# Moving a third of the merge-gate projection into the prompt attention

## The chip, the cores and the metric

The kernel runs on one core of one Trainium2 chip. The metric is device time in microseconds (us) of one execution; the time given for a kernel is the median of its runs. TensorE is called PE in the rows, VectorE DVE, ScalarE ACT, GpSimd POOL and SyncE SP; SP mostly issues transfers.

## The reference, cut to what matters

One layer of a hybrid decoder runs three token mixers (sparse attention "nsa", mLSTM, forgetting attention "fox") over 1024 prompt tokens and 64 new tokens. All columns come from one projection, and the last 3072 of them are the merge gates:

```
z = x @ w_in + b_in                       # x: 1088 tokens x 1024; w_in: 1024 x 5528
(nq, nkv, ng, mq, mk, mv, mo, mi, mf, fq, fk, fv, ff, gm) = split(z)
merge = sigmoid(gm).reshape(B, L, 3, 1024)
...
proj = einsum('blmc,mcd->blmd', stack([o_nsa, o_ml, o_fox], axis=2), w_branch)
y = einsum('blmd,blmd->bld', merge, proj)  # the gates are needed here, after the mixers
out = y @ w_out
x = LayerNorm(alpha * x + out);  x = LayerNorm(alpha * x + moe(x))
```

Each of the mixers on the prompt is a masked softmax attention or a chunked linear one: scores from 128 queries against up to 1024 keys, exponentials, a weighted sum of values.

## The kernel before, in words

The program is a sequence of phases, each a block of five instruction streams (one per engine) that are written out by hand and tied by semaphores. Between phases stands a barrier of all engines. Every engine works its own stream strictly in the order in which the loops emit it, so an instruction that waits holds everything behind it on its engine.

**Projection** (`project`). The normalised tokens lie transposed in two parts, `x_hi` and `x_lo`, and each block of 128 output columns of `w_in` is split likewise: ACT copies `w_raw` to `w_hi` (L1288), DVE subtracts to give `w_lo` (L1380). A product is three matmuls a contraction block (hi.hi, hi.lo, lo.hi; L1255), 24 for eight blocks. There are 44 column blocks: 20 for the mixers, then 24 of merge gates. The 1088 tokens are cut in three chunks (`MCH`) of 364, 362 and 362, so a column block is three units of 24 matmuls, 132 units in all. ACT evacuates each (L1317 for gates), SP stores the gates to `gate_scratch` (L1187).

From unit 67 on, decode (the 64 new tokens) and the scans that the prompt needs run as side steps between the units: `STEPS` lists 52 of them, one a unit, and each engine has a generator that is advanced by `side.upto(u)`. The last step stores the new mLSTM states (L372 to L374), and POOL, having waited for these stores, loads what attention needs first: queries, keys and the slope table (L1486 to L1489).

**Prompt attention** (`attention`). There are 48 units: for each branch (`sel`, `win`, `fox`) 8 query tiles of 128 in a listed order, each for two pairs of heads. A unit on query tile i has nb key blocks: i + 1 of them, in `win` at most 5. The orders of the tiles give these nb, two units each: 4, 8, 1, 7, 2, 6, 3, 5 in sel; 5, 1, 5, 2, 5, 3, 5, 4 in win; 8, 1, 7, 2, 6, 3, 5, 4 in fox. All engines step through v = -2 .. 48:

```
PE:   scores(v+2); turn(v, groups 0,1); values(v-1); turn(v, groups 2..); misc(task of v)
DVE:  reciprocal(v); maxima(v+2); copies(v) [group 1]; outputs(v-1); misc
ACT:  copies(v) [groups 0,2,3,4]; exponentials(v+2); decays(v) if v < 8; misc
POOL: ratios(v); diagonal(v+3) in fox; mLSTM parts; add(v-3); causal(v) if v < 8
```

`scores` (L1679) is one or two chunks of up to 4 key blocks; DVE adds slopes or forget sums and takes maxima (L1800); ACT takes exponentials in place (L2005); `turn` transposes the 2 nb + 1 tiles of a unit in groups of four (L1697), which ACT and DVE copy out of PSUM (L1999, L1812); `values` multiplies by the values (L1713). The misc tasks (compressed blocks, mLSTM) fill steps -2 to 26.

**After it** come the merge (sigmoid of the stored gates, branch projections, L2112), the output projection, the router, the experts and the last LayerNorm.

## Time and profile before

| what | value |
|---|---|
| median of 3 runs | 1519.19 us (1518.12 to 1521.09) |
| span of the profiled execution, first to last instruction | 1512.9 us |
| PE busy | 1378.2 us (91% of the span) |
| DVE, ACT, POOL busy | 613.6, 491.9, 301.9 us |
| projection | up to 644.8 us |
| attention | 649.1 to 893.6 us |

The profiled execution has a span of 1512.9 us; no other time of its own is shown, so 1519.19 - 1512.9 = 6.3 us is taken as what a run has around the span. A PE row's "us" includes the drain of a matmul, so rows of PE overlap; the pace is read from start to start.

### The profile page before, as it was taken

To read this page: it belongs to the slowest core of one execution; us is meant where nothing else is said; L and a number is where in the kernel's file an instruction comes from. 1 tells how busy PE (TensorE), PEld (TensorE's weight loads), DVE (VectorE), ACT (ScalarE), POOL (GpSimd) and SP (SyncE) were. 2 spreads that over 40 slices of the span, in tenths; PEclk is the share of its full clock that TensorE was granted. 3 is DMA by queue.
4 is the path that set the end of the run, shared out by engine and by line. 5 is a ranking of instruction groups with operands and counts; after the bars stand their busy time and mean duration, and the time that the engine had idled before them with its cause. 6 is when DMAs were issued, how large, how long until landed. Compare 5 with 4: busy or idle time off the path is not lost. (4 is left out here: it accounts for less than half of the span.)

```text
span 1512.9 us, 23347 instructions
## 1 busy us (share of the span) xinstructions
PE 1378.2 (91%) x8773; PEld 1165.0 (77%) x8773; DVE 613.6 (41%) x1608; ACT 491.9 (33%) x920; POOL 301.9 (20%) x406
## 2 busy tenths in 40 slices
PE   5999999999999999978889879989985999999945
PEld 4999999999898889946665655668875888888812
DVE  6222212212323214044677547864563333333317
ACT  5422221222122321136455644320011434333233
POOL 5211150020102000003333200001043222323203
PEclk9999999999999999969999989989986999999977
DMA  7244393262625225780004037742126788888755
GB/s 210 71 155 146 124 243 116 59 182 70 185 64 158 70 64 73 191 228 15 1 2 161 23 102 257 238 155 74 63 75 180 254 281 269 279 275 255 264 203 201
DMA packets 188961, 228.28 MB, mean 151 GB/s; under 512 B 47607, under 2 KB 157303, under 8 KB 187487
## 3 DMA queue, kind: packets, MB, share of 16 engines
q1 hardware_dynamic: 176270, 186.25, 40.6%
q0 software_dynamic: 12592, 40.71, 8.5%
q8 instruction: 63, 1.03, 0.3%
q14 instruction: 36, 0.29, 0.1%
HBM read 167.89 MB, written 60.19 MB: 151 GB/s over the span
## 5 line engine op out<-in xcount | busy, mean ns | idle before, releaser
L1255 PE MATMUL psum<-proj_x_hi,proj_w_hi 128*128 128x362 f32 (+1 forms) x1056 | 356.8, 338 | 1.5 <-POOL proj_x_lo L1461 0.8
L1255 PE MATMUL psum<-proj_x_hi,proj_w_lo 128*128 128x362 f32 (+1 forms) x1056 | 346.3, 328 | 0.0
L1255 PE MATMUL psum<-proj_x_lo,proj_w_hi 128*128 128x362 f32 (+1 forms) x1056 | 346.3, 328 | 0.0
L1255 PEld LDWEIGHTS psum<-proj_x_hi,proj_w_hi 128*128 128x128 f32 x1056 | 199.2, 189 | 8.3 <-issue 2.2
L1255 PEld LDWEIGHTS psum<-proj_x_lo,proj_w_hi 128*128 128x128 f32 x1056 | 199.5, 189 | 0.0
L1255 PEld LDWEIGHTS psum<-proj_x_hi,proj_w_lo 128*128 128x128 f32 x1056 | 199.0, 188 | 0.0
L1380 DVE TENSOR_TENSOR proj_w_lo<-proj_w_raw,proj_w_hi 128x1024 fp32r<-128x1024 f32 x44 | 54.0, 1227 | 271.4 <-ACT proj_w_hi L1288 271.3
L1317 ACT ACTIVATE proj_sig<-psum,proj_bias 128x362 f32<-128x362 f32 (+1 forms) x72 | 40.2, 563 | 238.6 <-PE psum L1255 229.0
L2112 PE MATMUL psum<-branches_t,merge_branch_w 128*128 128x362 f32 (+1 forms) x288 | 91.2, 480 | 8.1 <-DMA merge_branch_w<-in_w_branch 8.1
L2617 PEld LDWEIGHTS psum<-moe_xgt,expert_gate_w 128*128 128x128 f32 x512 | 85.0, 193 | 13.2 <-issue 13.2
L2617 PE MATMUL psum<-moe_xgt,expert_gate_w 128*128 128x192 f32 x512 | 91.9, 334 | 0.7 <-ACT moe_xgt L2661 0.7
L2112 PEld LDWEIGHTS psum<-branches_t,merge_branch_w 128*128 128x128 f32 x288 | 55.7, 195 | 43.2 <-DMA branches_t<-branch_scratch 9.4
L2617 PE MATMUL psum<-moe_xgt,expert_up_w 128*128 128x192 f32 x512 | 88.4, 326 | 0.0
L2617 PEld LDWEIGHTS psum<-moe_xgt,expert_up_w 128*128 128x128 f32 x512 | 84.1, 190 | 0.0
L1335 ACT ACTIVATE proj_feat<-psum,proj_bias 128x362 f32<-128x362 f32 (+1 forms) x51 | 28.5, 564 | 156.2 <-PE psum L1255 153.7
L2005 ACT ACTIVATE attn_scores<-attn_scores,attn_least 128x640 f32<-128x640 f32 (+7 forms) x96 | 71.1, 743 | 23.0 <-DVE attn_least L1800 22.7
L1697 PEld LDWEIGHTS psum<-const,attn_scores 128*128 128x128 f32 x408 | 45.9, 147 | 36.7 <-issue 18.7
L1999 ACT COPY attn_probs_t<-psum 128x512 f32<-128x512 f32 (+2 forms) x94 | 46.6, 511 | 81.2 <-PE psum L1697 81.1
L1697 PE MATMUL psum<-const,attn_scores 128*128 128x128 f32 x408 | 64.2, 294 | 7.7 <-ACT attn_probs_t L1999 6.8
L2574 POOL DMA_INDIRECT expert_rows<-moe_y_out,moe_idx_to x32 | 47.3, 1479 | 111.2 <-ACT moe_y_out L2679 106.4
L2707 DVE TENSOR_TENSOR moe_wd_lo<-expert_down_w,moe_wd_hi 128x2048 fp32r<-128x2048 f32 x16 | 36.7, 2292 | 69.9 <-ACT moe_wd_hi L2666 69.9
L2233 PE MATMUL psum<-mix_w_hi,y_hi 128*128 128x512 f32 (+1 forms) x144 | 59.0, 409 | 1.6 <-DVE mix_w_lo L2310 1.6
(465 smaller groups left out, 2184.6 us busy)
## 6 DMA issues: line engine op xcount, KB each, us to landing
proj_w_raw<-in_w_in SPq DMA_DIRECT2D x43, 512.0 KB, 5.0
expert_gate_w<-in_moe_w_gate SPq DMA_DIRECT2D x16, 1024.0 KB, 5.5
expert_up_w<-in_moe_w_up SPq DMA_DIRECT2D x16, 1024.0 KB, 11.0
expert_down_w<-in_moe_w_down SPq DMA_DIRECT2D x16, 1024.0 KB, 8.4
merge_sig<-gate_scratch SPq DMA_DIRECT2D x24, 544.0 KB, 3.9
gate_scratch<-proj_sig SPq DMA_DIRECT2D x48, 181.0 KB, 2.0
final_pair<-expert_rows SPq DMA_DIRECT2D x8, 1024.0 KB, 11.7
feature_scratch<-proj_feat SPq DMA_DIRECT2D x13, 512.0 KB, 3.0
```

Source lines behind the costliest of these rows:

```text
L1255: mm = nc.tensor.matmul(k.ps[u % RING][:, 0:w], b[wt][:, x % 2, kk, :], b[xx][:, kk, a0:a0 + w], start=(kk == 0 and i == 0), stop=(kk == K ...
L1317: nc.scalar.activation(b["sig"][:, nsig % SIG, 0:w], ps[:, 0:w], ACT.Identity, bias=b["bias"][:, x:x + 1]).then_inc(s["evac_done"], 1)
L1335: nc.scalar.activation(dst, ps[:, 0:w], ACT.Identity, bias=bias, scale=SCALE if kind in SCALED else 1.0).then_inc(s["evac_done"], 1)
L1380: nc.vector.tensor_tensor(b["w_lo"][:, x % 2], b["w_raw"][:, x % RAW], b["w_hi"][:, x % 2].bitcast(F32), ALU.subtract).then_inc(s["w_lo_do ...
L1697: mm = nc.tensor.transpose(k.ps[bank_of[u, g]][:, n % 4 * P:(n % 4 + 1) * P], src, k.c("ident"))
L1999: nc.scalar.copy(b["probs_t"][:, u % 2, t[0]:t[-1] + 1, :].rearrange("p n q -> p (n q)"), k.ps[bank_of[u, g]][:, 0:len(t) * P]).then_inc(s ...
L2005: nc.scalar.activation(row, row, ACT.Exp, bias=b["least"][:, u, npieces[u] - 1, e:e + 1], scale=-1.0, accum_out=b["sums"][:, u, e:e + 1]). ...
L2112: mm = nc.tensor.matmul(k.ps[u % 8][:, 0:w], b["branch_w"][:, g % RING, kk, :], br_all[:, 2 * m + kk, a0:a0 + w], start=(kk == 0), stop=(k ...
L2233: mm = nc.tensor.matmul(k.ps[2 * (t % 2) + half][0:r, :], y[yy][:, kk, t * P:t * P + r], b[ww][:, kk, half * 512:(half + 1) * 512], start= ...
L2574: nc.gpsimd.indirect_dma_start(k.y_dram, bass.IndirectOffsetOnAxis(ap=b["idx_to"][0:n, x, j:j + 1], axis=0), b["y_out"][0:n, x, j, :], Non ...
L2617: mm = nc.tensor.matmul(k.ps[fh][:, c0:c0 + CAP], wt[:, x, kk, fh * P:(fh + 1) * P], b["xgt"][:, x, kk, :], start=(kk == 0), stop=(kk == K ...
L2707: nc.vector.tensor_tensor(b["wd_lo"][:, x], ew["wd"][:, x], b["wd_hi"][:, x].bitcast(F32), ALU.subtract).then_inc(s["wd_lo_done"], 1)
```

## The change

The chunks of tokens become 384, 384 and 320. For the 24 gate blocks the projection makes only the first two; the third, the last 320 tokens (`LATE`), is made in the attention phase. Their `x_hi` and `x_lo` stay in SBUF. A gate block is done in two halves h of four contraction blocks, 48 halves of 12 matmuls of 320 columns: in step v, PE does half v + 1, four matmuls after the first chunk of scores, four after two groups of transposes, four at the end. SP loads the raw weights of a half again (256 KB), ACT copies them to `g_hi`, POOL subtracts to `g_lo`, and every second step ACT evacuates a sum and SP stores it. PSUM bank 7 holds the sum, so `values` has one bank where it had two. Side steps are placed by half units, one or two apart (three once), 79 half units from unit 66 on. Buffers are overlaid to make room, the mLSTM output is stored tile by tile, and the fox values are loaded with the other fox loads.

```diff
-MCH = [(0, 364), (364, 362), (726, 362)]
+MCH = [(0, 384), (384, 384), (768, 320)]
+LATE = 2
+LATE_AT, LATE_W = MCH[LATE]
...
+STEPS = ([("turn_cmp0", 2), ("turn_cmp1", 2), ("sums", 2), ("cmp0", 1), ("rows", 1), ("cmp1", 1), ("ends", 1), ("cmp2", 1), ("bounds", 1), ("cmp3", 2),
+          ("state0", 2), ("state1", 2), ("turn0_0", 2), ("state2", 2), ("turn1_0", 2), ("state3", 2), ("turn2_0", 1), ("turn3_0", 2)]
...
+         + [("out_1", 2), ("new_s", 1), ("new_g", 1), ("new_w", 2)] + [(f"up{x}", 2) for x in range(4)] + [("last", 1)])
+STEP_AT = {x: sum(n for _, n in STEPS[:i]) for i, (x, _) in enumerate(STEPS)}
+SIDE_FROM = 66
...
-        while self.next is not None and SIDE_FROM + STEP_AT[self.next] <= u:
+        while self.next is not None and 2 * SIDE_FROM + STEP_AT[self.next] <= half:
...
+    units = [(0, 0), (1, 0), (0, 1), (1, 1), (0, 2), (1, 2)] + [(x, n) for x in range(2, NZ) for n in range(3)] + [(x, n) for x in range(NZ, NB) for n in range(LATE)]
...
             for u, (x, n) in enumerate(units):
+                side.upto(2 * u)
...
-                side.upto(u)
+                side.upto(2 * u + 1)
...
+            def gate_weights(h):
+                g, k0 = h // 2, h % 2 * KH
+                dt, m = divmod(g, 3)
+                c0 = C_GM + m * D + dt * P
+                sp.dma_start(b["g_raw"][:, h % 2], io["w_in"][0].rearrange("(k p) n -> p k n", p=P)[:, k0:k0 + KH, c0:c0 + P]).then_inc(s[f"g_raw{h % 2}"], 16)
...
+            for v in range(-1, NU + 2):
+                if v >= 1 and v % 2 == 1 and v // 2 < NG:
+                    g = v // 2
+                    sp.wait_ge(s["g_evac"], g + 1)
+                    sp.dma_start(k.sig_dram[g][:, LATE_AT:T], b["g_sig"][:, g % 2, :]).then_inc(s[f"g_stored{g % 2}"], 16)
...
+                    if (kind, t) == ("ml_o", PT - 1):
+                        fox_loads()
...
+                h = v + 4
+                if 4 <= h < 2 * NG:
+                    sp.wait_ge(s["g_lo_done"], h - 1)
+                    gate_weights(h)
...
                     mm.then_inc(s["scores_mm"], 1)
+                    if c == 0:
+                        gate(u - 1, 0, 4)
+
+            def gate(h, m0, m1):
...
+                if m0 == 0:
+                    pe.wait_ge(s["g_lo_done"], h + 1)
+                    if h % 2 == 0 and h >= 2:
+                        pe.wait_ge(s["g_evac"], h // 2)
+                for m in range(m0, m1):
+                    j, i = divmod(m, 3)
+                    kk = h % 2 * KH + j
+                    wt, xx = (("g_hi", "x_hi"), ("g_hi", "x_lo"), ("g_lo", "x_hi"))[i]
+                    mm = nc.tensor.matmul(k.ps[7][:, 0:LATE_W], b[wt][:, h % 2, j, :], late[xx][:, kk, :], start=(kk == 0 and i == 0), stop=(kk == KD - 1 and i == 2))
...
-                if u >= 2:
-                    pe.wait_ge(s["out_done"], u - 1)
+                if u >= 1:
+                    pe.wait_ge(s["out_done"], u)
...
             for v in steps:
                 if v + 2 < NU:
                     scores(v + 2)
+                else:
+                    gate(v + 1, 0, 4)
                 if 0 <= v < NU:
                     turn(v, range(min(2, ngroups[v])))
+                gate(v + 1, 4, 8)
                 if v >= 1:
                     values(v - 1)
                 if 0 <= v < NU:
                     turn(v, range(2, ngroups[v]))
+                gate(v + 1, 8, 12)
...
+            def gate_low(h):
+                pool.wait_ge(s["g_hi_done"], h + 1)
+                nc.gpsimd.tensor_tensor(b["g_lo"][:, h % 2], b["g_raw"][:, h % 2], b["g_hi"][:, h % 2].bitcast(F32), ALU.subtract).then_inc(s["g_lo_done"], 1)
...
+                if 2 <= v + 2 < 2 * NG:
+                    gate_low(v + 2)
...
+            def gate_high(h):
+                act.wait_ge(s[f"g_raw{h % 2}"], 16 * (h // 2 + 1))
+                if h >= 2:
+                    act.wait_ge(s["g_mm"], h - 1)
+                nc.scalar.copy(b["g_hi"][:, h % 2], b["g_raw"][:, h % 2]).then_inc(s["g_hi_done"], 1)
...
             for v in steps:
+                if v >= 1 and v % 2 == 1 and v // 2 < NG:
+                    gate_out(v // 2)
                 if 0 <= v < NU:
                     copies(v)
...
                 if v in task_at:
                     misc(task_at[v])
+                if 2 <= v + 2 < 2 * NG:
+                    gate_high(v + 2)
```

## Rows read from the trace of the kernel before

**Rows 1.** The page: the span, and the first part's row of PE.
```profile
span 1512.9 us, 23347 instructions
...
PE 1378.2 (91%) x8773; PEld 1165.0 (77%) x8773; DVE 613.6 (41%) x1608; ACT 491.9 (33%) x920; POOL 301.9 (20%) x406
```

**Rows 2.** Windows: us, busy (count) PE PEld DVE ACT POOL, clock, DMA.
```profile
645.00:690.00 45.00, 34.14 (x205) 22.13 (x207) 19.49 (x52) 20.23 (x49) 3.97 (x9) 0.73 0.78 203
...
663.00:894.00 231.00, 203.49 (x1764) 140.17 (x1764) 144.55 (x615) 132.29 (x337) 66.25 (x136) 0.95 0.19 54
```

**Rows 3.** Timeline of PE: start, us, line; 362 columns, then 512.
```profile
303.37 0.33 PE L1255 MATMUL psum<-proj_x_hi,proj_w_hi 128*128 128x362 f32 x1
...
307.16 0.33 PE L1255 MATMUL psum<-proj_x_hi,proj_w_lo 128*128 128x362 f32 x1
...
1041.23 0.39 PE L2233 MATMUL psum<-mix_w_hi,y_hi 128*128 128x512 f32 x1
...
1046.50 0.39 PE L2233 MATMUL psum<-mix_w_lo,y_hi 128*128 128x512 f32 x1
```

**Rows 4.** Timeline, projection to attention: state stores, ahead loads, first scores and maximum.
```profile
593.28 0.61 SPq L372 DMA_DIRECT2D out_s_mlstm_c<-side_mem  x1
...
616.63 0.56 POOL L1489 DMA_DIRECT2D ahead_bias<-in_bias  x1
...
644.51 0.32 PE L1255 MATMUL psum<-proj_x_hi,proj_w_lo 128*128 128x362 f32 x1
...
649.15 2.08 PE L1679 MATMUL psum<-ahead_ksel,ahead_nq 64*128 64x512 f32 x4 [4.32 <-PEq L2860]
...
651.38 0.69 DVE L1800 CUSTOM_DVE_ANT_0 attn_scores<-psum,ahead_bias 128x512 f32<-128x512 f32 x1 [18.67 <-PE psum L1679]
```

**Rows 5.** DMA issues, 500 to 700 us: KB each, median us to landing.
```profile
ahead_bias<-in_bias POOLq DMA_DIRECT2D x1, 2304.0 KB, 12.9
```

**Rows 6.** Timeline: start of step 0's PE work, and attention's last output.
```profile
663.23 1.49 PE L1679 MATMUL psum<-ahead_ksel,ahead_nq 64*128 64x512 f32 x4 [2.20 <-DVE attn_least L1800]
...
893.29 0.29 DVE L1826 TENSOR_TENSOR attn_fox_out<-psum,attn_probs_t 128x128 f32<-128x128 f32 x1 [1.42 <-PE psum L1713]
```

**Rows 7.** Timeline of a step: unit of 7 key blocks, exponentials of 2.
```profile
853.96 1.09 PE L1697 MATMUL psum<-const,attn_scores 128*128 128x128 f32 x8
...
854.99 1.75 PE L1713 MATMUL psum<-attn_probs_t,z_values 128*64 128x128 f32 x28
...
856.67 0.87 PE L1697 MATMUL psum<-const,attn_scores 128*128 128x128 f32 x6
...
857.36 0.97 ACT L1999 COPY attn_probs_t<-psum 128x512 f32<-128x512 f32 x2 [1.82 <-PE psum L1697]
...
858.21 0.52 ACT L2005 ACTIVATE attn_scores<-attn_scores,attn_least 128x256 f32<-128x256 f32 x1
...
859.11 0.20 ACT L2005 ACTIVATION_READ_ACCUMULATOR attn_scores<-attn_scores,attn_least 128x1 f32 x1
```

**Rows 8.** Timeline of the next step: second-chunk maxima, exponentials of 6 blocks.
```profile
860.32 0.35 DVE L1800 CUSTOM_DVE_ANT_0 attn_scores<-psum,running_max,attn_least 128x128 f32<-128x128 f32 x1
...
861.65 0.08 DVE L1800 DVE_READ_ACCUMULATOR2_ANT attn_least<- 128x1 f32 x1
861.76 0.94 ACT L2005 ACTIVATE attn_scores<-attn_scores,attn_least 128x768 f32<-128x768 f32 x1 [1.42 <-DVE attn_least L1800]
...
863.52 0.19 ACT L2005 ACTIVATION_READ_ACCUMULATOR attn_scores<-attn_scores,attn_least 128x1 f32 x1
```

**Rows 9.** Groups by line: ACT copies a block of weights in the projection.
```profile
L1288 ACT CAST proj_w_hi<-proj_w_raw 128x1024 fp32r<-128x1024 f32 x44 | 45.7, 1039 | 10.4 <-DMA proj_w_raw<-in_w_in 10.4
```

**Rows 10.** Groups by line and shape, POOL: subtraction and addition from SBUF.
```profile
L1475 POOL TENSOR_TENSOR proj_x_norm<-proj_x_norm,proj_ln_b 128x1024 f32<-128x1024 f32 x8 | 19.2, 2398 | 96.1 <-DVE proj_x_norm L1376 96.1
L1461 POOL TENSOR_TENSOR proj_x_lo<-proj_x_full,proj_x_hi 128x384 fp32r<-128x384 f32 x16 | 18.2, 1156 | 3.6 <-ACT proj_x_hi L1302 3.5
```

**Rows 11.** Waits in attention: who for whom, total us, times, longest.
```profile
PE psum L1697 <- ACT attn_probs_t L1999: 7.8, 9, 2.4
PE psum L1679 <- ACT branch_t L2020: 7.6, 5, 2.1
```

More of the change, by code:

```diff
@@ L610, in out @@
             mm.then_inc(s["res_turned"], 1)
-        for q in range(4):
+        yield "state0"
+        states(0)
+        yield "state1"
+        states(1)
+        yield "turn0_0"
+        pe.wait_ge(s["cmp_done"], 1)
+        pe.wait_ge(s["row_out"], 16 * 2)
+        turn_quads(0, 0)
+        yield "state2"
+        states(2)
+        yield "turn1_0"
+        turn_quads(0, 1)
+        yield "state3"
+        states(3)
+        for q in (2, 3):
             yield f"turn{q}_0"
-            if q == 0:
-                pe.wait_ge(s["cmp_done"], 1)
-                pe.wait_ge(s["row_out"], 16 * 2)
             turn_quads(0, q)
@@ L993, in memory @@
             nc.vector.tensor_tensor(y, y, b["norm_row"][:, :], ALU.mult).then_inc(s["res_done"], 1)
-        for q in range(4):
+        yield "state0"
+        states(0)
+        yield "state1"
+        states(1)
+        yield "turn0_0"
+        copy_quads(0, 0)
+        yield "state2"
+        states(2)
+        yield "turn1_0"
+        copy_quads(0, 1)
+        yield "state3"
+        states(3)
+        for q in (2, 3):
             yield f"turn{q}_0"
@@ L1048, in side_programs, with project @@
     return early_loads, sync, tensor, scalar, vector, gpsimd
-def project(k, zd, zg, td, a, br_dec, right, ahead):
+def project(k, zd, zg, td, a, br_dec, right, ahead, late):
     nc, io = k.nc, k.io
@@ L1076, in project @@
     groups = [(0, 3), (3, 3), (6, 3)]
-    width = lambda t0, cnt: sum(rows(t0 + j) for j in range(cnt))
     src = lambda t: io["x_prompt"][0, t * P:(t + 1) * P, :] if t < PT else io["x_sample"].rearrange("b t d -> (b t) d")
-    units = [(0, 0), (1, 0), (0, 1), (1, 1), (0, 2), (1, 2)] + [(x, n) for x in range(2, NB) for n in range(3)]
-    at = {x: u for u, x in enumerate(units)}
-    end = {x: at[(x, 2)] for x in range(NB)}
+    units = [(0, 0), (1, 0), (0, 1), (1, 1), (0, 2), (1, 2)] + [(x, n) for x in range(2, NZ) for n in range(3)] + [(x, n) for x in range(NZ, NB) for n in range(LATE)]
+    end = {x: u for u, (x, n) in enumerate(units)}
+    x_chunk = lambda part, n, kk: late[part][:, kk, :] if n == LATE else b[part][:, kk, MCH[n][0]:MCH[n][0] + MCH[n][1]]
     name = lambda x: ZBLOCKS[x][0] if x < NZ else "gate"
@@ L1188, in _ @@
                     nsig += 1
-                if n == 2:
+                if u == end[x]:
                     if x + RAW < NB:
@@ L1348, in _ @@
             for u in range(len(units)):
+                side.upto(2 * u)
                 if u >= 2:
@@ L1351, in _ @@
                 x, n = units[u]
-                if n == 2 and x + 2 < NB:
+                if u == end[x] and x + 2 < NB:
                     high(x + 2)
@@ L1355, in _ @@
                     scratch_free(act)
-                side.upto(u)
+                side.upto(2 * u + 1)
         @block.vector
@@ L1429, in _ @@
             for u in range(len(units)):
+                side.upto(2 * u)
                 x, n = units[u]
-                if n == 2:
+                if u == end[x]:
                     if x + 2 < NB:
@@ L1481, in _ @@
             scratch_free(pool)
-            side.upto(len(units))
+            side.upto(2 * len(units))
             pool.wait_ge(ss["side_out"], SIDE_OUT)
@@ L1514, in queries_of, with attention @@
     return tb["fq" if kind == "fox" else "nq"][64 * e:64 * e + HD, hp, c0:c1]
-def attention(k, z, zg, tb, a, br):
+def attention(k, z, zg, tb, a, br, late):
     nc, io = k.nc, k.io
     NOUT, NS = 4, 3
+    KH = KD // 2
+    NG = 3 * KD
     rs = k.rs
@@ L1967, in diagonal @@
                 nc.gpsimd.affine_select(b["fox_diag"][:, n % 3, :, :], a["cm"][:, 2 * hp:2 * hp + 2, i * P:(i + 1) * P], [[0, 2], [-1, P]], ALU.is_ge, NEG, base=0, channel_multiplier=1).then_inc(s["diag_set"], 1)
+            for h in range(2):
+                gate_low(h)
             for v in steps:
@@ L2852, in build @@
             ahead = {}
+            late = {n: att.enter_context(nc.sbuf_tensor(f"late_{n}", [P, KD, LATE_W], F32R)) for n in ("x_hi", "x_lo")} | {"bias": left(att, "late_bias", [P, 3 * KD])}
             with ExitStack() as dec:
@@ L2857, in build @@
                 br_dec = left(dec, "branches_new", [P, 6, ND])
-                project(k, zd, zg, td, a, br_dec, right, ahead)
+                project(k, zd, zg, td, a, br_dec, right, ahead, late)
             nc.clear_and_free_semaphores(k.used)
@@ L2867, in build @@
             k.att_const = left(att, "att_table", [P, SPLITS[1] - SPLITS[0]])
-            br = [right.enter_context(nc.sbuf_tensor(f"branch{m}_t", [P, 2, SEQ], F32, side="right")) for m in range(2)]
-            attention(k, z, zg, tb, a, br)
+            br = right.enter_context(nc.sbuf_tensor("branch_t", [P, 2, SEQ], F32, side="right"))
+            attention(k, z, zg, tb, a, br, late)
             right.close()
```

136 lines of the change are left out of this document (81 added, 55 removed).

## The prediction

> **What bounds the kernel now.** I read the page first, then windows by stage, then timelines where the change cuts. PE is busy 91% of the span [rows 1], but a busy share does not say that PE sets the time: one must look at each stage. In the projection the next matmul starts 0.165 us after the last, unit after unit [rows 3]; columns taken away there are time taken away. In attention PE is busy 203.5 of 231 us and no engine is full [rows 2]. There the step is a round: scores, maxima, exponentials, transposes, copies, values. PE waits now and then for ACT, at most 2.1 to 2.4 us at once [rows 11], since the exponentials of step v are first needed in step v+2: ACT may run late by a step without anybody's noticing. The question for the change is whether that freedom stays.
>
> **What goes.** 24 gate blocks lose a chunk of 24 matmuls: 576 matmuls of 320 columns. Pace: 362 columns 23 starts in 3.79 us, 164.8 ns; 512 columns 23 starts in 5.27 us, 229.1 ns [rows 3]; so 0.429 ns a column, and 164.8 - 42 x 0.429 = 146.8 ns at 320. 576 x 0.1468 = 84.6 us less. The wider first chunks only move columns within 1088: nothing. The evacuations that go lay beside matmuls. The Trainium skill, "TensorE: Matmul & The Clock Gate", section "Back-to-back issue gap", gives N/2.4 + 2.5 ns for an isolated gap at full clock; by it the 576 would have cost 78 us and the gain be 6 us smaller. Its formula at 362 columns is 153 ns, the trace says 165, so the trace is used.
>
> **Side steps.** They lie at half units (24 x 174 ns / 2 = 2.1 us in the gate blocks) where they had whole ones of 4.0. PE's work in them is unchanged. Where a chain through DVE and ACT is longer than the new spacing, PE waits: some twenty steps stand a single half apart, and half a us each would be 10. I take 3 us (0 to 10).
>
> **Crossing into attention.** The last side step lies at half unit 210 of 216: three units of 24 x 174 ns (4.2 us) before the end Z of the projection, less about 1 us for the evacuation that SP awaits first, so at Z - 11.8. From its first store to the end of POOL's last ahead load took 617.2 - 593.3 = 23.9 us [rows 4]: before, that was over 27 us ahead of Z (644.8); now it ends at Z + 12.1. POOL holds the barrier until then. The slope table takes 12.9 us to land [rows 5], so it is there at Z + 24.4 at the earliest, while SP's first loads compete with it. The first maxima, which need it, started at Z + 6.5 (651.4) [rows 4]. That is 18 us lost (9, the barrier alone, to 25 with slow landings), and 3 more for steps -1 and 0, which get the new chain below: 21 us.
>
> **The new chain in each step.** PE's half v+1 waits in step v for `g_lo_done`. POOL makes it at the end of its step v-1, after ACT's `gate_high`, which stands at the very end of ACT's step v-1, behind the copies of unit v-1 and the exponentials of unit v+1. And ACT's copies of unit v-1 wait for PE's last transposes of step v-1. So PE in step v, after one chunk of scores, waits for all of ACT's step v-1 and a POOL subtraction; transposes, values and the second chunk of scores are queued behind. The freedom of a step is gone: one full round of PE, ACT and POOL is paid per step, in series. It is a sum of durations:
>
> Gate matmuls ahead of the last transposes: twice 4 x 0.147 and about 0.1 for each change of operand, 1.4. Eight transposes 1.03, say 1.0 (853.96 to 854.99) [rows 7]. Values of unit v-1 with p key blocks: 1.68 for 7 [rows 7], V = 0.24 p. Last transposes to the end of ACT's copies: 1.66 at 7 blocks [rows 7], from that by group counts 1.9 at 8, 1.3 at 6, 1.0 at 5, 0.5 at 4: A. Exponentials of unit v+2 with m blocks: 1.10 for 2 [rows 7], 1.95 for 6 [rows 8], so E = 0.67 + 0.213 m. `gate_high` casts 512 columns: half of 1.04 us [rows 9] and a fixed part, 0.6. `gate_low` subtracts 512 columns on POOL: 1024 columns of such an operation took 2.40, 384 took 1.16 [rows 10], so between 1.2 and 1.54; I take 1.3. Hand-overs 0.2.
>
> *Units of 4 to 8 blocks* (30 of 48, the last two without the chain): 1.4 + 1.0 + V (mean p 4.2: 1.0) + A (mean 1.1) + E (mean m 3.4: 1.4) + 0.6 + 1.3 + 0.2 = 8.0; 0.1 for a second chunk of scores: 8.1.
> *Units of 1 to 3 blocks* (18): the copy comes early, but the next unit is large and its second chunk of scores stands behind the first four gate matmuls. 0.7 + scores 0.6 (3 blocks at 0.21) + latency 0.15 + maxima of that chunk 1.4 in fox (860.32 to 861.73 [rows 8]), 1.0 else + E (m 5.7: 1.9) + 2.1 = 6.6.
>
> 28 x 8.1 + 18 x 6.6 + 7 for the last two = 353 us. ACT's `decays` (8 steps, 1.3 each) and mLSTM and compressed copies stand before `gate_high`: 18. Sum 371. Before, from step 0 to the last output 893.6 - 663.2 = 230 us [rows 6]. Growth: 141 us. The whole of PE's misc work and the last four gate matmuls lie beside ACT and cost nothing; without that cover they would cost 28 x 1 and 48 x 0.6 us. `gate_out` lies beside POOL's subtraction. One bank for `values` costs nothing: the output it waits for is a step old.
>
> **Transfers.** Raw halves are asked for two steps ahead, 15 us, for 256 KB: hidden. Only at step 24 SP puts 5 MB of fox loads before them. At the rate of rows 5 (2304 KB in 12.9 us) that is 28 us against 15: 13 at most; I take 5. At the start, halves 2 and 3 stand behind all first loads; the late slope table covers that.
>
> **The sum.** 1512.9 - 84.6 + 3 + 21 + 141 + 5 = 1598 us of span; a run has 6.3 more than this profile's span: 1605 us.
>
> By the Trainium skill, "GPSIMD Engine Reference", section "2.1 Instruction dispatch", a two-input operation has a floor of about 2.5 cycles an element; at the page's 1.2 GHz that would be 1.07 us for 512 columns, an estimate, and the sum 11 us lower. The 2.34 ns a column of rows 10 are above that floor; nothing there shows less.
>
> **Rivals.**
> *The matmuls fill PE's idle time.* For it: 27.5 us in which PE was not busy [rows 2], and drains counted as busy. Then attention grows by 84.6 - 27.5 = 57 us, and 1519 - 85 + 57 = 1491, with the late crossing 1512. It needs `gate_low` done when PE asks; it decides where the growth of a step stays under 1.7 us (82 / 48). Against it: the order of ACT's stream. 6%.
> *The matmuls simply add* (PE's order binds, ACT mostly ahead): -85 + 85 and the crossing: 1525 to 1555. It needs a chain near 6.6 us a step instead of 7.7. 10%.
> *The chain, and a low clock.* With PE waiting more, the granted clock could fall. It was 0.95 over attention, and 0.73 where PE waited most [rows 2]; PE's part of the chain is about 3.3 us a step, so 0.73 for 0.95 adds 30% of 155 us, 47: 1652. 8%. The same skill page on TensorE, section "HAM oscillation — how this bites in real kernels", says that waits between short bursts bring the clock down each time; in these rows it went down in the stretch with the longest waits and came back.
> *Side steps stall the projection*, 2 us at each of twenty, on top of matmuls that simply add: 1560 to 1580. 3%.
>
> **How the numbers follow.** The chain with its bounds has 72%. Down: POOL at 1.2, PE terms shorter, crossing 9, chain growth 110: 1560; up: POOL 1.54 (+11), crossing 25, fox loads 13, side 10: 1635, and part of the clock. I give 1552 to 1650. Below lie the two first rivals (16%, most of it above the median before), above the clock's. Within 0.2% is about what measurement can tell from no change. Faster 6%, same 2%, slower 92%.
>
> **What would show it.** After the change the projection should end near 563 us, the first maxima start near 588, and attention's steps take some 7.7 us, with PE waiting in each for POOL's `g_lo` behind ACT's `g_hi`, in all over 100 us; ACT's waits for transposes grow too. If PE's waits are short or for other things, the chain is wrong; if steps are near 6.6 us or less, I am off by an overlap that I did not see, most likely that ACT runs ahead of PE.

## The result, and the profile after

The changed kernel takes 1649.36 us (median of 4 runs, 1648.65 to 1658.86), the kernel before beside it 1519.49 us (median of 4, 1518.12 to 1521.09): a ratio of 1.0867, with a 95% interval of 1.0844 to 1.0890. It is slower by 130 us; forecast were 86 us and a time of 1605, with 1650 as the upper end. The median lies 0.6 us under that end, the ratio times the 1519.19 us of the kernel before (1650.9) 0.9 us over it.

The page and the groups of the changed kernel, against [rows 1]: PE is busy 38 us longer for the same 8773 matmuls, and POOL is idle 223 us ahead of the 48 subtractions.

```profile
span 1647.1 us, 23572 instructions
...
PE 1416.0 (86%) x8773; PEld 1184.5 (72%) x8773; DVE 621.9 (38%) x1608; ACT 518.0 (31%) x968; POOL 360.8 (22%) x454
...
L2011 POOL TENSOR_TENSOR attn_g_lo<-attn_g_raw,attn_g_hi 128x512 fp32r<-128x512 f32 x48 | 60.6, 1264 | 223.1 <-ACT attn_g_hi L2124 223.1
```

The waits from 590 to 1040 us (total us, times, longest), where before PE's longest were 2.1 to 2.4 us [rows 11]:

```profile
POOL attn_g_lo L2011 <- ACT attn_g_hi L2124: 223.1, 43, 8.7
PE psum L1762 <- POOL attn_g_lo L2011: 98.0, 41, 12.8
ACT attn_g_hi L2124 <- DMA attn_g_raw<-in_w_in: 43.6, 3, 34.4
```

PE waits for `g_lo`, and POOL, which makes it, waits for ACT's `g_hi`: the shape of the forecast. The timeline gives the marks by which the time is split here (start, us, engine, line): the projection's last matmul, POOL's last ahead load, the first scores behind the barrier, ACT's copy of half 2, the last output.

```profile
559.03 0.34 PE L1282 MATMUL psum<-proj_x_hi,proj_w_lo 128*128 128x384 f32 x1
...
574.67 0.56 POOL L1516 DMA_DIRECT2D ahead_bias<-in_bias  x1
...
590.29 2.08 PE L1745 MATMUL psum<-ahead_ksel,ahead_nq 64*128 64x512 f32 x4 [30.93 <-PEq L2977]
...
592.52 0.69 DVE L1888 CUSTOM_DVE_ANT_0 attn_scores<-psum,ahead_bias 128x512 f32<-128x512 f32 x1 [45.80 <-PE psum L1745]
...
610.44 1.15 ACT L2101 ACTIVATE attn_scores<-attn_scores,attn_least 128x1024 f32<-128x1024 f32 x1 [1.29 <-DVE attn_least L1888]
...
622.36 0.62 ACT L2124 CAST attn_g_hi<-attn_g_raw 128x512 fp32r<-128x512 f32 x1 [7.44 <-DMA attn_g_raw<-in_w_in]
...
1025.91 0.29 DVE L1914 TENSOR_TENSOR attn_num<-psum,attn_probs_t 128x128 f32<-128x128 f32 x1 [1.42 <-PE psum L1797]
```

The row at 610.44 is the first of the exponentials of unit 2 (8 key blocks, the end of step 0); the same row stands at 669.30 us in the kernel before. From such marks comes this table. Z is the end of the projection, E2 the start of the exponentials of unit 2, "end" the last output; all in us, all worked out from starts and durations in the timelines.

| kernel | Z | first scores | Z to E2 | E2 to end | end to end of span | span |
|---|---|---|---|---|---|---|
| before | 644.8 | 649.1 | 24.5 | 224.3 | 619.3 | 1512.9 |
| changed | 559.4 | 590.3 | 51.1 | 415.8 | 620.9 | 1647.1 |

So 134.2 us of span = -85.4 (projection) + 26.6 (crossing) + 191.5 (attention) + 1.6. Nothing happens behind attention. The windows of the changed kernel over projection's end and attention (PE, PEld, DVE, ACT, POOL busy, granted clock, DMA share, GB/s):

```profile
560.00:600.00 40.00, 9.71 (x72) 8.10 (x72) 2.24 (x6) 2.66 (x6) 5.35 (x8) 0.54 0.75 166
600.00:645.00 45.00, 27.94 (x153) 19.41 (x150) 15.96 (x42) 17.46 (x41) 4.91 (x7) 0.77 0.61 166
...
700.00:800.00 100.00, 81.70 (x650) 62.87 (x648) 44.04 (x188) 40.08 (x97) 36.70 (x54) 0.93 0.19 48
800.00:900.00 100.00, 76.96 (x532) 55.42 (x531) 37.66 (x150) 38.27 (x90) 29.47 (x45) 0.88 0.36 104
900.00:1026.00 126.00, 99.88 (x720) 76.94 (x720) 37.75 (x162) 47.52 (x112) 30.51 (x47) 0.88 0.18 48
```

The granted clock was 0.95 in attention before [rows 2]; from 610 to 1026 us it is 0.89 on the mean. One round shows both the chain and the clock. Step of a unit of 8 key blocks, from `g_lo` to the next `g_lo`:

```profile
909.20 1.26 POOL L2011 TENSOR_TENSOR attn_g_lo<-attn_g_raw,attn_g_hi 128x512 fp32r<-128x512 f32 x1 [6.95 <-ACT attn_g_hi L2124]
...
910.52 0.42 PE L1762 MATMUL psum<-late_x_hi,attn_g_hi 128*128 128x320 f32 x1 [1.96 <-POOL attn_g_lo L2011]
...
911.30 1.91 PE L1781 MATMUL psum<-const,attn_scores 128*128 128x128 f32 x8
...
912.86 0.62 PE L1762 MATMUL psum<-late_x_lo,attn_g_hi 128*128 128x320 f32 x1
...
914.21 2.10 PE L1797 MATMUL psum<-attn_probs_t,z_values 128*64 128x128 f32 x32
916.23 1.09 PE L1781 MATMUL psum<-const,attn_scores 128*128 128x128 f32 x8
...
917.41 0.79 ACT L2095 COPY attn_probs_t<-psum 128x512 f32<-128x512 f32 x2
...
918.09 0.41 ACT L2101 ACTIVATE attn_scores<-attn_scores,attn_least 128x128 f32<-128x128 f32 x1
...
918.87 0.60 ACT L2124 CAST attn_g_hi<-attn_g_raw 128x512 fp32r<-128x512 f32 x1
...
919.55 1.27 POOL L2011 TENSOR_TENSOR attn_g_lo<-attn_g_raw,attn_g_hi 128x512 fp32r<-128x512 f32 x1 [7.95 <-ACT attn_g_hi L2124]
```

Read it as a sum: gate matmuls 0.78, transposes 1.56, gate matmuls 1.35, values 2.02, last transposes to ACT's last copy 1.97 (916.23 to 918.2), exponentials 0.8, `gate_high` 0.6, hand-over and `gate_low` 1.35: 10.4 us, with no slack anywhere. By my terms the same round was 1.4 + 1.0 + 1.9 + 1.9 + 0.9 + 0.6 + 1.3 + 0.2 = 9.2. The 1.2 us that are missing lie in two pieces: eight transposes that took 1.56 us and not 1.0, and four gate matmuls that took 1.35 us and not 0.7. Both are PE at about half pace, behind its wait of 1.96 us. The eight transposes of 911.30 took 1.91 us with their drain, the eight of 916.23, when PE had been at work for 6 us, 1.09. The granted clock of these stretches is at its lower level (0.50, 1.2 GHz) in the first and at its upper one (1.00, 2.4 GHz) in the second:

```profile
911.50:914.50 3.00, 3.00 (x17) 2.67 (x17) 0.69 (x1) 0.59 (x1) 0.10 (x1) 0.50 0.58 142
916.00:918.00 2.00, 1.76 (x17) 1.35 (x14) 0.36 (x2) 1.08 (x3) 0.00 (x0) 1.00 0.00 0
```

Not every round looks like this. From E2 to the end the trace's record of the granted clock has 22 stretches at the lower level, 95.6 us in all. A step, taken from the exponentials of one unit to those of the next, lasts 8.9 us on the mean (forecast: some 7.7). The steps from step 9 on, the one at the fox loads left out, sort themselves so (mean us, number of steps):

| unit transposed in the step | forecast | clock at 2.4 GHz throughout | partly at 1.2 GHz |
|---|---|---|---|
| 4 to 8 key blocks | 8.1 | 8.0 (12) | 10.0 (10) |
| 1 to 3 key blocks | 6.6 | 6.8 (4) | 7.5 (10) |

At the upper level the chain costs what was forecast; what is missing comes where the lower level was granted.

### The profile page after: what moved, and what is told of

Same layout as the page of the kernel before. It is cut to its first block and busy times, and to the rows that moved or that the text cites. A ratio compares the mean times of both kernels' runs of the same rounds, so it can differ in the third digit from the quotient of the medians.

```text
span 1647.1 us, 23572 instructions
## 1 busy us (share of the span) xinstructions
PE 1416.0 (86%) x8773; PEld 1184.5 (72%) x8773; DVE 621.9 (38%) x1608; ACT 518.0 (31%) x968; POOL 360.8 (22%) x454
## 5 line engine op out<-in xcount | busy, mean ns | idle before, releaser
L1282 PE MATMUL psum<-proj_x_hi,proj_w_hi 128*128 128x384 f32 x704 | 247.2, 351 | 1.1 <-POOL proj_x_lo L1488 1.1
L1282 PE MATMUL psum<-proj_x_hi,proj_w_lo 128*128 128x384 f32 x704 | 238.0, 338 | 0.0
L1282 PE MATMUL psum<-proj_x_lo,proj_w_hi 128*128 128x384 f32 x704 | 237.6, 338 | 0.0
L1762 PE MATMUL psum<-late_x_hi,attn_g_hi 128*128 128x320 f32 x192 | 71.5, 373 | 98.0 <-POOL attn_g_lo L2011 98.0
L1282 PEld LDWEIGHTS psum<-proj_x_hi,proj_w_hi 128*128 128x128 f32 x704 | 133.8, 190 | 7.6 <-POOL proj_x_lo L1488 2.4
L1282 PEld LDWEIGHTS psum<-proj_x_lo,proj_w_hi 128*128 128x128 f32 x704 | 133.8, 190 | 0.0
L1282 PEld LDWEIGHTS psum<-proj_x_hi,proj_w_lo 128*128 128x128 f32 x704 | 133.5, 190 | 0.0
L1762 PEld LDWEIGHTS psum<-late_x_hi,attn_g_hi 128*128 128x128 f32 x192 | 41.3, 215 | 124.6 <-POOL attn_g_lo L2011 120.7
L2011 POOL TENSOR_TENSOR attn_g_lo<-attn_g_raw,attn_g_hi 128x512 fp32r<-128x512 f32 x48 | 60.6, 1264 | 223.1 <-ACT attn_g_hi L2124 223.1
L2228 PE MATMUL psum<-branches_t,merge_branch_w 128*128 128x384 f32 (+1 forms) x288 | 90.4, 476 | 9.6 <-DMA merge_branch_w<-in_w_branch 9.6
L1781 PE MATMUL psum<-const,attn_scores 128*128 128x128 f32 x408 | 73.4, 326 | 0.0
```

The lines of the kernel that those rows point to most:

```text
L1282: mm = nc.tensor.matmul(k.ps[u % RING][:, 0:w], b[wt][:, x % 2, kk, :], x_chunk(xx, n, kk), start=(kk == 0 and i == 0), stop=(kk == KD - 1 ...
L1762: mm = nc.tensor.matmul(k.ps[7][:, 0:LATE_W], b[wt][:, h % 2, j, :], late[xx][:, kk, :], start=(kk == 0 and i == 0), stop=(kk == KD - 1 an ...
L1781: mm = nc.tensor.transpose(k.ps[bank_of[u, g]][:, n % 4 * P:(n % 4 + 1) * P], src, k.c("ident"))
L2011: nc.gpsimd.tensor_tensor(b["g_lo"][:, h % 2], b["g_raw"][:, h % 2], b["g_hi"][:, h % 2].bitcast(F32), ALU.subtract).then_inc(s["g_lo_done ...
L2228: mm = nc.tensor.matmul(k.ps[u % 8][:, 0:w], b["branch_w"][:, g % RING, kk, :], br_all[:, 2 * m + kk, a0:a0 + w], start=(kk == 0), stop=(k ...
```

## The experiments

All compare with runs of the kernel before on the same chip; its median there was 1519.55 to 1520.48 us. The ratio to it and its 95% interval stand in brackets.

**1. The split put first in the step.** Both preparation steps move; no work changes.

```diff
 # ACT, step v
+                if 2 <= v + 2 < 2 * NG:
+                    gate_high(v + 2)
                 if 0 <= v < NU:
                     copies(v)
...
-                if 2 <= v + 2 < 2 * NG:
-                    gate_high(v + 2)
 # POOL, step v
                 if 0 <= v < NU:
                     ratios(v)
+                if 2 <= v + 2 < 2 * NG:
+                    gate_low(v + 2)
...
-                if 2 <= v + 2 < 2 * NG:
-                    gate_low(v + 2)
```

> ACT's gate_high(v+2) is moved from the end of ACT's step v to its beginning, POOL's gate_low(v+2) from the end of POOL's step to right behind ratios(v); nothing else changes. Chain theory: a half is then split about a step before PE asks for it, PE's waits for g_lo (98 us in all after the change) fall under 15 us, and attention, 416 us from the exponentials of unit 2 to the last output, comes down to 290 to 310: 1525 to 1545 us for the whole. Rival (the added matmuls bind by PE's order, the waits are only where their time shows): the waits move to other semaphores and the time stays above 1620.

1556.16 us (1.0234, 1.0206 to 1.0261): 93 us less than the changed kernel. E2 to end fell from 415.8 to 311.5, and among PE's waits none for `g_lo` is left. Behind 585 us:

```profile
PE psum L1762 <- ACT attn_g_sig L2130: 14.2, 15, 1.5
```

So the order within ACT's and POOL's steps, not the 576 matmuls, is the greater part of the loss. It came 11 us short of the forecast, because ACT's wait for raw halves, 43.6 us in the changed kernel, grew: over the whole stretch from 555 us

```profile
ACT attn_g_hi L2124 <- DMA attn_g_raw<-in_w_in: 63.9, 5, 32.6
```

where 32.6 us are the crossing itself (34.4 in the changed kernel). 17.9 us of the rest lie in one piece at 621.17, where half 2 was wanted earlier than before but still loaded behind everything else, and Z to E2 rose to 64.9. A second piece lay at the fox loads: one interval between the exponentials of neighbouring units is 15.1 us there, and 4.5 in experiment 3, which has no raw halves to load.

**2. ACT's part alone.** `gate_high` first, `gate_low` left at the end of POOL's step: the diff of experiment 1 without its last four changed lines.

> Only ACT's gate_high(v+2) is moved to the start of its step; POOL's gate_low(v+2) stays at the end of POOL's. My prediction put the end of ACT's step (behind the copies and the exponentials) as the place where the freedom of a step is lost. If that is so, POOL, which waits for nothing late in its own step, gives g_lo in time and the time is that of the version with both moved, 1556 us, within 10. If POOL's place binds as well, 1580 to 1620.

1575.58 us (1.0362, 1.0328 to 1.0397). It gives 74 of the 93 us. The time lies between my two ranges (up to 1566, and from 1580 on): POOL's place binds too, in the first dozen steps only, where `causal` stands before `gate_low` and waits for ACT's `decays`, which stand behind ACT's exponentials. From unit 12 to unit 27 the intervals between exponentials are those of experiment 1 to a tenth of a microsecond. The wait of `causal`, first here, then in experiment 1 (waits from 590 us):

```profile
POOL running_max L2024 <- ACT running_max L2085: 66.0, 8, 19.5
```
```profile
POOL running_max L2024 <- ACT running_max L2085: 30.0, 7, 6.9
```

**3. The matmuls without the preparation.** Left out: loads, copies and subtractions of halves 2 to 47; all 576 matmuls stay.

```diff
-                    pe.wait_ge(s["g_lo_done"], h + 1)
+                    pe.wait_ge(s["g_lo_done"], min(h + 1, 2))
```

> Left out: the loads, copies and subtractions of halves 2 to 47; PE multiplies by the split weights of halves 0 and 1 throughout, all 576 matmuls stay. Chain theory: what the matmuls cost without any chain, 1515 to 1540 us, a little under the version that splits first. Rival (matmuls bind by PE's order): above 1620.

1530.04 us (1.0060, 1.0037 to 1.0082). E2 to end is 300.3 us: the moved matmuls by themselves add 300.3 - 224.3 = 76 us in attention, against the 85 us that they free in the projection. PE is busy 280.6 of 301 us there, at a clock of 0.99: little idle time was left after them.

```profile
605.00:906.00 301.00, 280.62 (x2302) 212.07 (x2300) 143.08 (x601) 141.69 (x354) 65.75 (x135) 0.99 0.17 50
```

**4. The preparation without the matmuls.** Left out: 10 of a half's 12 matmuls.

```diff
                 for m in range(m0, m1):
+                    if m not in (0, 3 * KH - 1):
+                        continue
```

> Left out: 10 of the 12 matmuls of each half (its first and its last stay); loads, copies, subtractions and waits stay as they are. Chain theory: the loop through PE, ACT and POOL stays and only 7 or 8 matmuls of 0.15 to 0.2 us leave it per step, about 1.4 us of 8.5: attention 350 us and the whole near 1582 (1565 to 1600). Rival (the matmuls are the cost): attention as before the change, 230 us, with projection 85 us shorter and the crossing 36 us longer: 1470 us.

1621.11 us (1.0667, 1.0635 to 1.0699). With 480 matmuls fewer the kernel is only 28 us faster than the changed one; E2 to end is 389.9. That settles chain against matmuls. But I had expected 67 us (1565 to 1600), and two things were wrong. The steps at the upper clock level last 7.1 us (6 units of 4 to 8 blocks) and 6.3 (3 smaller ones) here, 8.0 and 6.8 in the changed kernel: the matmuls gave 0.5 to 0.9 us a step and not 1.4. And the clock fell to 0.81, from 95.6 to 146.8 us at the lower level. How the missing 39 us divide between the two is not shown.

```profile
609.00:998.00 389.00, 267.74 (x1835) 187.17 (x1831) 147.02 (x598) 165.37 (x400) 122.24 (x181) 0.81 0.26 69
```

**5. PE kept busy while it waits.** 24 matmuls of 192 columns, into unused columns of bank 7, ahead of each wait for `g_lo` (the wait for the bank's evacuation moves before them).

```diff
                 if m0 == 0:
+                    if h % 2 == 0 and h >= 2:
+                        pe.wait_ge(s["g_evac"], h // 2)
+                    for _ in range(24 if 0 < h < 2 * NG - 1 else 0):
+                        nc.tensor.matmul(k.ps[7][:, LATE_W:512], late["x_hi"][:, 0, 0:P], late["x_hi"][:, 1, 0:512 - LATE_W], start=(h % 2 == 0), stop=(h % 2 == 0))
                     pe.wait_ge(s["g_lo_done"], h + 1)
```

> Added: 24 matmuls of 192 columns ahead of PE's wait for each half but the first and last, into the unused columns of bank 7 (their sums are never read), 2 us of work a step at full pace put where PE stands idle for about 2.4 us a step. The split matmuls and transposes ran in part at half pace: transposes start 117 ns apart on the mean where the split comes first, 151 ns in the changed kernel. Theory (the granted clock falls in the waits and PE's pieces then run slowly at the start of every round, some 25 to 30 us in all): the granted clock rises to 0.97 or more, and the time falls by 5 to 25 us although PE does 90 us more work. Rival (the clock is no part of it): the work that doesn't fit in the waits adds, 10 to 40 us slower.

1685.18 us (1.1085, 1.1056 to 1.1114): 36 us slower, so the expectation of a gain was wrong. But the same pieces ran faster: the granted clock in attention was 0.96 (610 to 1065 us), not the 0.97 expected, and 0.89 in the changed kernel. The groups of transposes in the changed kernel and in this one:

```profile
L1781 PE MATMUL psum<-const,attn_scores 128*128 128x128 f32 x408 | 73.4, 326 | 0.0
```
```profile
L1783 PE MATMUL psum<-const,attn_scores 128*128 128x128 f32 x408 | 60.1, 283 | 0.0
```

The 24 were too many: they take 24 x 0.082 us (192 columns at 0.429 ns), about 2 us a step, and stood ahead of work that was ready; and the wait for the bank's evacuation, now ahead of them, came out at 33.4 us in all. So this run tells of the clock, but not of its worth. **With 8** of them:

> As the run with 24 added matmuls of 192 columns a step, with 8 (0.7 us a step). With 24 PE's transposes and split matmuls ran at full pace (transposes 119 ns apart instead of 151) and the time grew by 36 us, since the 24 stood in the way by 1.4 us a step. If 8 fill only time in which PE waits, and raise the clock in part, the time falls by 3 to 15 us from 1649; if they don't raise it, or stand in the way, it grows by 0 to 15 us.

1638.29 us (1.0761, 1.0732 to 1.0790), 11 us faster than the changed kernel by the medians, and 7 by the profiles from E2 to the end (408.6), with 46 x 8 matmuls more to do. The granted clock of the profiled execution is 0.941 (0.930 before the eight were added), transposes 302 ns on the mean:

```profile
L1783 PE MATMUL psum<-const,attn_scores 128*128 128x128 f32 x408 | 66.0, 302 | 0.0
```

The time at the lower level from E2 to the end fell from 95.6 to 54.6 us. Sorted as above, the steps at the upper level last as long as they did (8.2 and 6.8 us), but 7 of the 36 are now touched by the lower one where 20 were. Added work that makes a kernel faster leaves little but the clock as the reason: it is a term of its own here.

**6. The ahead loads on SP's queue.** The five loads and their two waits move from POOL to the end of SP's projection program.

```diff
-            pool.wait_ge(ss["side_out"], SIDE_OUT)
...
-            pool.dma_start(ahead["bias"][:, :, :].rearrange("p h t -> p (h t)"), io["bias"])...
+            sp.wait_ge(ss["side_out"], SIDE_OUT)
...
+            sp.dma_start(ahead["bias"][:, :, :].rearrange("p h t -> p (h t)"), io["bias"])...
             sp.wait_ge(s["tables_loaded"], 16)
```

> POOL's five ahead loads are issued by SP instead, behind the same waits, at the end of SP's projection program. After the change POOL issued them at 572.4 to 575.2 and the barrier was passed at 590.3 only. Theory A (the barrier waits until POOL's own transfers have landed, 11.2 us for the slope table): the barrier is passed at 577 to 580, and then the first maxima wait for the slope table until 586 to 589; about 4 us gained. Theory B (something else holds the barrier): it is passed near 590 as it was, no time gained. My prediction's picture (barrier right behind POOL's issue) would have had it at 577 in the changed kernel already, and is out.

1641.98 us (1.0787, 1.0756 to 1.0817). The loads were issued at the same time as before the edit (572.35 to 574.96 us); the barrier, at POOL's first instruction behind it, was passed 13 us earlier:

```profile
576.93 0.15 POOL L2007 MEMSET z_values<- 128x32 f32 x1 [116.38 <-POOLq L2977]
...
586.78 0.69 DVE L1888 CUSTOM_DVE_ANT_0 attn_scores<-psum,ahead_bias 128x512 f32<-128x512 f32 x1 [39.36 <-DMA ahead_bias<-in_bias]
```

Issued by POOL, the slope table took 11.2 us to land (585.9 us) and the barrier came at 590.3, 15.6 behind the issue; issued by SP, the barrier came 2.5 us behind the issue, and then the first maxima waited for the table. With the changed kernel there are eight versions in which POOL issues it and nothing comes later: the table lands at 580.8 to 585.9 us, and the barrier follows 4.4 us behind in each. So this phase does not end before POOL's own transfers have landed. The exponentials of unit 2 come 10 us sooner behind Z (40.8 us); attention was 7 us longer in this profile (422.6), at 112.6 us of the lower clock level, and the medians give 7 us.

**7. Raw halves 2 and 3 earlier.** SP asks for them behind the running maxima.

```diff
                 sp.dma_start(a["cm"][:, h, :], k.cm_dram[h].partition_broadcast(P)).then_inc(rs["cm_loaded"], 16)
+            for h in range(2, 4):
+                sp.wait_ge(s["g_lo_done"], h - 1)
+                gate_weights(h)
             for j in range(2):
                 for name in ("mq", "mk"):
```

> Only SP's order changes: the raw weights of halves 2 and 3 are asked for behind the running maxima, ahead of the mLSTM and window loads. ACT waited 7.4 us for half 2 at step 0 in the changed kernel. Theory (I priced this order at nothing, and it costs the time by which half 2 comes late through ACT, POOL and PE): 7 to 12 us gained, 1638 to 1643. Rival (the wait only takes the place of one for the values or mLSTM loads, which now come later): within 3 us of 1649.

1640.95 us (1.0811, 1.0774 to 1.0848): 8.4 us gained by the medians, though the two intervals just touch, and 8.1 from E2 to the end (407.7), 5.3 of them by unit 12. ACT's wait for half 2 (7.44 us at 622.36) is gone and PE's longest wait for `g_lo` fell from 12.8 to 5.3 us.

**8. Side steps still closer.** Fifteen half units fewer from the first decode group's mLSTM on (parts of the lines).

```diff
-[("ml_s_0", 2), ("ml_t_0", 1), ("ml_v_0", 2), ("ml_s_1", 2), ("ml_t_1", 1), ("ml_v_1", 3), ("out_0", 1)]
+[("ml_s_0", 1), ("ml_t_0", 1), ("ml_v_0", 1), ("ml_s_1", 1), ("ml_t_1", 1), ("ml_v_1", 1), ("out_0", 1)]
...
-("turn3_1", 2)] + [(f"{x}_1", n) for x, n in zip(GROUP_STEPS, (2, 1, 2, 1, 1, 2))]
+("turn3_1", 1)] + [(f"{x}_1", 1) for x in GROUP_STEPS]
...
-[("out_1", 2), ("new_s", 1), ("new_g", 1), ("new_w", 2)] + [(f"up{x}", 2) for x in range(4)]
+[("out_1", 1), ("new_s", 1), ("new_g", 1), ("new_w", 1)] + [(f"up{x}", 1) for x in range(4)]
```

> The side steps from the first decode group's mLSTM on are placed one half unit apart throughout, so that the last lies 15 half units (7.5 units of 4.15 us, 31 us) earlier. If the crossing costs what the run with SP's issue says (the barrier waits until POOL's own transfers have landed), the barrier is passed 3.5 to 4.5 us behind the projection's last matmul as before the change, 26 us sooner, and the exponentials of unit 2 start 24 to 28 us behind it instead of 51. Steps that are packed closer may stall PE: 0 to 8 us, to be read at the projection's end (559.4 us now). Together 20 to 27 us less: 1622 to 1630 us. Rival (packing costs what it saves): the projection ends at 575 or later and nothing is gained.

1646.78 us (1.0808, 1.0784 to 1.0833): 3 us less by the medians, 0.5% by the ratios, where 20 to 27 us were expected; the rival came. Z to E2 is 24.5 us, exactly as before the change. But Z moved from 559.4 to 582.4, and attention took 422.8 us in this profile, 7 more, with 116.1 at the lower clock level. PE's longest waits from 400 us to Z:

```profile
PE psum L1282 <- DVE proj_w_lo L1407: 6.6, 2, 5.9
PE psum L598 <- DVE side_ml_w L990: 4.5, 1, 4.5
PE psum L612 <- DVE side_res L1006: 3.9, 1, 3.9
```

The packed steps are chains through DVE and ACT that PE, in its order, has to sit out. The 5.9 us are another thing: SP asked for a block of raw weights at 554.68, POOL for the slope table at 555.52, and the weights came when the table had come:

```profile
569.45 1.05 ACT L1315 CAST proj_w_hi<-proj_w_raw 128x1024 fp32r<-128x1024 f32 x1 [12.18 <-DMA proj_w_raw<-in_w_in]
```

Most of what the crossing gave (26.6 us), the projection took (23.0). PE's waits there are 18.4 us in all, and 1.7 in the changed kernel: 17 of the 23 us, the rest I have not assigned.

**9. Four edits together**: those of experiments 1, 7 and 8, and the fox loads, in four parts, behind the raw weights of each step.

```diff
+                if 0 <= v - step_of["ml_o", PT - 1] < 4:
+                    fox_loads(v - step_of["ml_o", PT - 1])
```

> Four edits together: the split first in ACT's and POOL's step; raw halves 2 and 3 ahead of the mLSTM loads; the fox loads spread over four steps behind each step's raw weights; side steps from the first group's mLSTM on one half unit apart. By the run with matmuls alone, attention from the exponentials of unit 2 is 300 us; with the crossing back at 25 us behind the projection's end at 559 to 565, and 620 us behind attention: 559 + 25 + 300 + 620 + 3 = 1507, so 1500 to 1515 us, 4 to 19 faster than before the change. If the loads still come late at step 0 or at the fox loads, 1520 to 1530.

1527.69 us (1.0047, 1.0030 to 1.0063), and not 1500 to 1515. Attention was as forecast (E2 to end 299.5), Z was 585.2 and not 565.

**10. The decode memory moved.** Experiments 1 and 7, the fox loads spread, the changed kernel's step spacing; and `mem` and `m_new` stand elsewhere in SBUF, so that POOL's ahead loads wait for `mem_done` alone.

```diff
-            pool.wait_ge(ss["side_out"], SIDE_OUT)
             pool.wait_ge(ss["mem_done"], 4 * DB)
             for j in range(2):
                 pool.dma_start(ahead["nq"][:, j, :], ...)
...
+            pool.wait_ge(ss["side_out"], SIDE_OUT)
```

> The split first in ACT's and POOL's step, raw halves 2 and 3 ahead of the mLSTM loads, fox loads spread, side steps at the changed kernel's spacing, and the decode memory moved in SBUF so that POOL's ahead loads wait for the memory's last update and not for its stores to land (19 us later). What is left at the crossing is the landing of those stores: barrier at 576, exponentials of unit 2 at 594 to 597 instead of 610. 558 + 37 + 300 + 620 = 1515 of span, 1515 to 1521 us: no slower than before the change to the measurement's grain. If the barrier is held by something else than POOL's transfers and the stores, it stays at 587 and the time is 1528.

1524.73 us (1.0028, 1.0013 to 1.0043), 4 over the expected range. The barrier came at 583.6, not 576: POOL's loads were now issued at 546.92, together with the stores of the states, and the last of these stores was issued at 566.53 where it had been 553.33. POOL still waits for them before the barrier, which came 17 us behind that issue; in the changed kernel the same wait had ended 19 us behind it.

**11. With six half units of side steps taken out where experiment 8 had no stall**, on top of experiment 10.

```diff
-("turn3_1", 2)] + [(f"{x}_1", n) for x, n in zip(GROUP_STEPS, (2, 1, 2, 1, 1, 2))]
+("turn3_1", 1)] + [(f"{x}_1", 1) for x in GROUP_STEPS]
...
-[("out_1", 2), ("new_s", 1), ("new_g", 1), ("new_w", 2)]
+[("out_1", 1), ("new_s", 1), ("new_g", 1), ("new_w", 1)]
```

> As the version with the memory moved, and only those side steps a half unit apart at which the closer version did not stall (turn3_1, the second decode group, out_1, new_w: 6 half units, 12.5 us). The stores of the states then land at 560, the barrier is passed 5 us behind the projection and exponentials of unit 2 start 25 us behind it. 559 + 25 + 300 + 620 = 1504 of span, 1503 to 1511 us: 0.5 to 1% faster than before the change. If these steps stall after all, the projection ends at 565 to 570 and the time is 1512 to 1518.

1514.21 us (0.9953, 0.9935 to 0.9972): faster than the kernel before by 0.5%, and the fastest version here. E2 to end is 299.8, Z to E2 27.5, Z 565.7: one wait of 7.1 us for `proj_w_lo` is left in the projection. The raw weights were asked for at 532.90, a microsecond ahead of the slope table, and ACT had them at 553.31. So the time is 3 us above the forecast's upper end, within the 1512 to 1518 given for steps that stall. The window from unit 2 to the end, to be set against that of experiment 3:

```profile
593.00:893.00 300.00, 279.44 (x2295) 211.14 (x2295) 142.99 (x601) 165.05 (x399) 122.37 (x180) 0.99 0.34 91
```

## Why the prediction was wrong

The direction and the chain as its mechanism were right; the size was off by 44 us, 1649 against 1605. The step that failed is the clock, which stood in the sum at nothing and cost some 32 us. The start, also at nothing, and the crossing add some 8 and 6.

- **Projection, -84.6, and side steps, +3.** Measured -85.4 together: the first was right, and of the 3 us nothing is seen.
- **Crossing, +21.** Measured 26.6. What was wrong in it is "POOL holds the barrier until then", with the barrier right behind POOL's issue: it held it until its transfers had landed, 15.6 us behind the issue of the slope table. Before, the issue lay 32 us ahead of the first scores [rows 4], and the wait could not be seen. POOL's last load was also issued later than forecast (done at Z + 15.9, not Z + 12.1), and the first maxima started at Z + 33.1 where 24.4 was forecast. That the sum is off by 6 only is partly luck: some of the wait I had put down to the slope table's landing, and the 3 us for steps -1 and 0 were not needed, since the 26.6 are all there at the first maxima.
- **The chain, +141.** Right as a mechanism, and in its price at the upper clock level (8.0 and 6.8 us a step for 8.1 and 6.6). That the free step is lost at the end of ACT's step is what experiments 1 and 2 show; the pieces without the clock were priced well (values 2.0 for 1.9, last transposes to copies 1.97 for 1.9, `gate_high` 0.6, `gate_low` 1.27 for 1.3 in the round above). The growth was 191.5, fox loads and start in it.
- **The clock.** This is the mis-sized term: I left it out of the sum (the upper bound has "part of the clock") and made it a rival with 8%, "the chain, and a low clock", 1652 us. That is the case that came. The granted clock over attention was 0.89 for 0.95; transposes are busy 88.0 us in all (73.4 + 14.6) and 72.9 in experiment 1, split matmuls 210.2 and 192.8: 32 us that the busy time alone shows. The clock's own record gives nearly the same: from E2 to the end PE was busy 80.6 us at the lower level, 8.4 in experiment 1, and half of the difference is 36 us. Against the kernel before (18.5) it is 31. The groups of the split matmuls by `g_hi` and of transposes, first in the changed kernel (those of the ratios; those of the scores stand in experiment 5), then in experiment 1 (those of the scores; the ratios took 13.9 us):

```profile
L1762 PE MATMUL psum<-late_x_hi,attn_g_hi 128*128 128x320 f32 x192 | 71.5, 373 | 98.0 <-POOL attn_g_lo L2011 98.0
...
L1781 PE MATMUL psum<-const,attn_ratio 128*128 128x128 f32 x48 | 14.6, 305 | 1.0 <-ACT attn_probs_t L2095 1.0
```
```profile
L1762 PE MATMUL psum<-late_x_hi,attn_g_hi 128*128 128x320 f32 x192 | 64.7, 337 | 14.2 <-ACT attn_g_sig L2130 14.2
...
L1781 PE MATMUL psum<-const,attn_scores 128*128 128x128 f32 x408 | 59.0, 279 | 0.0
```

  The two prices were bound together: PE waits in nearly every step (41 times) because of the chain, so the clock had to be asked for in the same sentence. The Trainium skill, "TensorE: Matmul & The Clock Gate", section "HAM oscillation — how this bites in real kernels", tells of a kernel in which each wait for a transfer is longer than the burst of matmuls before it, and every burst starts at the lower clock. The trace agrees in part: the granted clock is 0.88 to 0.93 from 700 us on with the waits and 0.99 without them (experiment 11), but the waits are shorter than the bursts here (2.4 us on the mean, in steps of 8.9), and only some of the rounds are touched.
- **The start, priced at nothing.** "The late slope table covers that" failed. Halves 2 and 3 cost 5 to 8 us (experiment 7): the table lets the maxima start at 592.5, the halves were wanted at 615 and came at 622.
- **Fox loads, +5.** The interval between exponentials there was 12.7 us, between neighbours of 7.8 and 7.9: 5. The number is right; that interval has a stretch at the lower clock level in it, so part of the 5 may be the clock's.
- **"PE's misc work and the last four gate matmuls cost nothing."** In the round above the last four (917.65 to 918.4) lie beside ACT, as said. The rest is not tested by itself.

In numbers: 141 + 5 + 8 for the start + 32 for the clock = 186 of 191.5. The clock's 32 are busy time, not time taken out by a run, so this split is an estimate; 5 us are not assigned, and 3 more if the start cost 5.

The rival "matmuls simply add" was half right: alone they add 76 us in attention (experiment 3), so that this change without its chain could have saved 85 - 76 = 9 us, less what the crossing costs. It lost because the chain came on top.

## What to carry to other kernels

Before work is moved into the gaps of another phase, ask where in each engine's step its hand-over stands: the same copy and subtraction cost over 90 us more at the end of the step than at its beginning, and at its beginning, with the loads in time, nothing that shows (299.5 us in experiment 9, 300.3 without them in experiment 3). A chain that makes PE wait in each round must be priced with part of PE's pieces at the lower clock: here 20 of 36 rounds were touched, by 0.7 to 2 us each. And what is moved out of a long, well-fed phase shortens the cover of the side work that ran beside it; here that cover had been hiding the landing of POOL's transfers and the stores of the states.

## What the runs showed of the hardware that was not expected

- The end of the projection phase waited for POOL's own transfers, though the program has no wait for their landing there: barrier 15.6 us behind the last issue from POOL's queue and 4.4 behind its landing, 2.5 us behind the same issue from SP's.
- 8 idle-filling matmuls a step made the kernel 11 us faster, 24 made it 36 us slower.
- What was issued beside POOL's 3.8 MB of ahead loads was late: the last of the nine stores of the states was issued at 566.53 instead of 553.33 us (experiment 10), and ACT had a block of raw weights at 553.31 that was asked for at 532.90 (experiment 11), where such a load has a median of 5.2 us in the changed kernel.
- Of four matmuls of 320 columns between other work the second starts 0.23 us behind the first, the others 0.147 us apart, at the upper clock level (experiment 11, 699 to 712 us). The work behind the four starts 0.67 to 0.77 us after the first of them, where the pace gives 0.59: 0.08 to 0.18 more. The allowance of 0.1 in my sum was about right.
